# The last 256 columns of each output projection, row block by row block

### Which function is being tuned?

```python
def reference(x, ...):
    # block 1: h = rmsnorm(x, norm_pre); ... state-space, differential and memory attention -> y
    x = x + rmsnorm(y @ w_out, norm_post)
    # block 2: h = rms_norm(x, norm_g_2); ... gated convolution and gated linear attention -> y
    x = rms_norm(x + y @ w_out_2, final_g_2)
    # block 3: h = rmsnorm(x, ln_g) * (1 + scale) + shift; p = h @ w_in_3 + b_in_3
    #          ... mLSTM and sparse attention -> y
    return rmsnorm(x + gate * (y @ w_out_3), final_g_3)
```

### What was edited?

The fourth stage of each output projection is narrowed to 256 columns (1536 to 1791). The last 256 columns become stages ("wor", block, row block, half): their four weight slots stay in the ring while the four row blocks are gone through in turn, and the root, the scaling, the next block's root and the turn of a row block are placed between these passes. The turn is now a float32 matmul of x with a diagonal matrix of the row's reciprocal roots, in place of a scaled copy on ScalarE and a transpose. Gain and split go in halves of a row block. Three further edits are in block 3: the gate scan and its exponentials become stages of their own, later in the script; two waits there name the last turn; and the four ring slots of the compression weights are released one by one.

```diff
+TURN_BANKS = ((4, 5, 6, 7), (0, 1, 4, 5), (6, 7, 2, 0), (1, 4, 5, 6))
+def wo_columns(st):
+    if st[0] == "wor":
+        return slice(D - 256, D)
+    return slice(st[2] * NC, min((st[2] + 1) * NC, D - 256))
...
-    script += [tile("kvc", 0), ("turn", "gates", 0), tile("kvc", 1), ("mg_rows", 0), tile("kvc", 2), tile("kvc", 3), NZ[0], ("cmp", 0),
+    script += [tile("kvc", 0), ("turn", "gates", 0), tile("kvc", 1), ("mg_rows", 0), tile("kvc", 2), ("mg_scan", 0), tile("kvc", 3), ("mg_exp", 0), NZ[0], ("cmp", 0),
...
+                elif l % 8 == 7 and b == 1:
+                    mm.then_inc(s_cmp_used, 1)
...
-    K.slot_used["cmp"] = lambda st, sub: bk.filled(st, 1)
+    K.slot_used["cmp"] = lambda st, sub: (s_cmp_used, sub + 1) if sub < 3 else bk.filled(st, 1)
...
+            if kind == "in":
+                nc.vector.tensor_scalar(K.row_scale[blk][:, tt, :], K.ident[:, :], r, None, ALU.mult).then_inc(s_hn, 1)
...
+        def ending(blk, nxt):
+            out = lambda tt: [("rms", "out", blk, tt), ("final", blk, tt)]
+            row = lambda tt: [("wor", blk, tt, 0), ("wor", blk, tt, 1)]
+            if nxt is None:
+                return [st for tt in range(TT) for st in row(tt) + out(tt)]
+            rms = lambda tt: ("rms", "in", nxt, tt)
+            half = lambda tt, h: [("norm_gain", nxt, tt, h), ("norm_lo", nxt, tt, h)]
+            turn = lambda tt: ("norm", nxt, tt)
+            return row(0) + out(0) + [rms(0)] + row(1) + out(1) + \
+                [("wor", blk, 2, 0), turn(0)] + half(0, 0) + [rms(1), ("wor", blk, 2, 1)] + out(2) + half(0, 1) + \
+                [("wor", blk, 3, 0), turn(1)] + half(1, 0) + [rms(2), ("wor", blk, 3, 1)] + out(3) + \
+                [turn(2)] + half(1, 1) + half(2, 0) + [rms(3), turn(3)] + half(2, 1) + half(3, 0) + half(3, 1)
...
+                K.split_at[first, sub] = ("norm_gain", nxt, 2, 1)
...
-                            mm = nc.tensor.transpose(K.ps(st, k4)[:, j * P:(j + 1) * P],
-                                                     K.hn[:, hn_at[st] % 2, kk * P:(kk + 1) * P], K.ident[:, :])
+                            mm = nc.tensor.matmul(K.ps(st, k4)[:, j * P:(j + 1) * P], lhsT=X[:, tt, kk * P:(kk + 1) * P],
+                                                  rhs=K.row_scale[st[1]][:, tt, :], start=True, stop=True)
...
+                elif st[0] == "wor":
+                    _, blk, tt, half = st
+                    yhi, ylo = K.mix_parts[blk]
+                    key, rows, owner = st[0:2], slice(tt * P, (tt + 1) * P), ("wor", blk, 0, 0)
+                    if half == 0:
+                        bk.take(pe, key, tt)
+                    for sub in (2 * half, 2 * half + 1):
+                        if tt == 0:
+                            pe.wait_ge(s_lo, split_no[owner, sub] + 1)
+                        hi, lo = slot_view[owner, sub](ring_hi), slot_view[owner, sub](ring_lo)
+                        for j in range(4):
+                            kk = 4 * sub + j
+                            for m, (y, w) in enumerate(((yhi, hi), (yhi, lo), (ylo, hi))):
+                                mm = nc.tensor.matmul(K.ps(key, tt)[:, 0:256], lhsT=y[:, kk, rows], rhs=w[:, j, :],
+                                                      start=(kk == 0 and m == 0), stop=(kk == KT - 1 and m == 2),
+                                                      skip_group_check=True)
...
```

More of the change, by code:

```diff
@@ L859, in act_at_n, with act_wo_row @@
             nc.scalar.activation(oss, oss, ACT.Sqrt, scale=1.0 / DF_V, bias=K.eps[:, 0:1]).then_inc(s_ort, 1)
[L861 to L866, removed]
+    def act_wo_row(act, st, tt):
+        c = wo_columns(st)
+        act.wait_ge(*bk.filled(st, tt))
+        K.act_square(act, st, tt, ps(st, tt)[:, 0:c.stop - c.start])
+        act.wait_ge(K.s_sq, K.squared[0])
+        act.sem_inc(bk.free_sem(st, tt), 1)
+    K.act_wo_row[1] = act_wo_row
     def reduce_angle(vec, L, x, turns):
@@ L1246, in vec_at_o, with vec_wo_row @@
         vec.sem_inc(K.y_done, 1)
-    def vec_wo(vec, L, st):
-        n = st[2]
-        if n == 0:
+    def vec_wo_row(vec, L, st, tt):
+        if st[0:3] == ("wo", 1, 0) and tt == 0:
             vec.wait_ge(s_fg, 16)
[L1252 to L1255, removed]
+        vec.wait_ge(*bk.half_released(st, tt))
+        cols = wo_columns(st)
+        nc.vector.tensor_tensor(mix[:, tt, cols], ps(st, tt)[:, 0:cols.stop - cols.start], gain_post[:, cols],
+                                ALU.mult).then_inc(bk.free_sem(st, tt), 1)
+    K.vec_wo_row[1] = vec_wo_row
     def vec_final(vec, L, st):
@@ L1260, in vec_final @@
             vec.wait_ge(s_back, 16 * TT)
-            for i in range(TT):
-                vec.wait_ge(*bk.released(("wo", 1, 3), i))
+        vec.wait_ge(*bk.released(("wo", 1, 3), tt))
+        vec.wait_ge(*bk.released(("wor", 1), tt))
         nc.vector.scalar_tensor_tensor(X[:, tt, :], mix[:, tt, :], K.rstd_out[:, tt:tt + 1], X[:, tt, :], ALU.mult,
@@ L1287, in block1 @@
             powers=act_powers, rope_tab=act_rope_tab, sp_b=act_sp_b, sp_c=act_sp_c, sp_d=act_sp_d, vturn=act_vturn,
-            gelu=act_gelu, ych_parts=act_ych_parts, at_s=act_at_s, at_t=act_at_t, at_n=act_at_n, wo1=act_wo)
+            gelu=act_gelu, ych_parts=act_ych_parts, at_s=act_at_s, at_t=act_at_t, at_n=act_at_n)
     K.stage("vec", tile1=vec_tile, x_rstd=vec_x_rstd, x_parts=vec_x_parts, m_rstd=vec_m_rstd, m_turn=vec_m_turn, ss_1=vec_ss_1,
@@ L1291, in block1 @@
             scan=vec_scan, rope=vec_rope, ych_parts=vec_ych_parts, at_s=vec_at_s, at_w=vec_at_w, at_v=vec_at_v, at_n=vec_at_n,
-            at_o=vec_at_o, wo1=vec_wo, final1=vec_final)
+            at_o=vec_at_o, final1=vec_final)
     return script
@@ L1665, in vec_ss, with vec_wo_row @@
                                            r[:, h % 2, vt, :], ALU.mult, ALU.mult).then_inc(K.y_done, 1)
-    def vec_wo(vec, L, st):
-        n = st[2]
-        if n == 0:
+    def vec_wo_row(vec, L, st, tt):
+        c = wo_columns(st)
+        if st[0:3] == ("wo", 2, 0) and tt == 0:
             vec.wait_ge(s_back, 16 * TT)
[L1671 to L1674, removed]
+        vec.wait_ge(*bk.filled(st, tt))
+        xs = X[:, tt, c]
+        nc.vector.tensor_tensor(xs, ps(st, tt)[:, 0:c.stop - c.start], xs, ALU.add).then_inc(bk.free_sem(st, tt), 1)
+    K.act_wo_row[2], K.vec_wo_row[2] = K.act_wo_square, vec_wo_row
     def vec_final(vec, L, st):
@@ L1690, in block2 @@
     K.stage("pe", gla_gate=pe_gate, gla_kt=pe_kt, gla_u=pe_u, gla_o=pe_o, gla_ss=pe_ss)
-    K.stage("act", tile2=act_tile, gla_gate=act_gate, gla_kt=act_kt, gla_o=act_o, gla_ss=act_ss, wo2=K.act_wo_square)
-    K.stage("vec", tile2=vec_tile, gla_gate=vec_gate, gla_u=vec_u, gla_ss=vec_ss, wo2=vec_wo, final2=vec_final)
+    K.stage("act", tile2=act_tile, gla_gate=act_gate, gla_kt=act_kt, gla_o=act_o, gla_ss=act_ss)
+    K.stage("vec", tile2=vec_tile, gla_gate=vec_gate, gla_u=vec_u, gla_ss=vec_ss, final2=vec_final)
     K.wo_src[2] = (T["w_out_2"][0], yT)
@@ L2005, in block3 @@
     s_gate = K.sem("gate_rows_act")
+    s_cmp_used = K.sem("compression_slots_used")
     s_gatev = K.sem("gate_rows_vec")
@@ L2394, in act_mg_rows @@
         act.wait_ge(s_keep, 16 * TT)
-        act.wait_ge(s_hn_done, hn_done)
+        act.wait_ge(*bk.filled(("norm", 3, TT - 1), KT // 4 - 1))
         r = slice(0, M_H)
@@ L2401, in act_mg_rows, with act_mg_exp @@
         nc.scalar.activation(rf[r, :], rf[r, :], ACT.Ln, bias=1.0).then_inc(s_gate, 1)
+    def act_mg_exp(act, L, st):
+        r = slice(0, M_H)
         act.wait_ge(s_gatev, 1)
@@ L2543, in vec_mg_rows @@
         vec.wait_ge(s_keep, 16 * TT)
-        vec.wait_ge(s_hn_done, hn_done)
+        vec.wait_ge(*bk.filled(("norm", 3, TT - 1), KT // 4 - 1))
         L(nc.vector.tensor_scalar(rb[r, :], ps(st, "f")[r, :], fb[r, 0:1], 0.0, ALU.add, ALU.min))
@@ L2555, in vec_mg_rows, with vec_mg_scan @@
         nc.vector.tensor_tensor(ra[r, :], ps(st, "i")[r, :], rb[r, :], ALU.subtract).then_inc(bk.free_sem(st, "i"), 1)
-        vec.wait_ge(*bk.released(st, "i"))
+    def vec_mg_scan(vec, L, st):
+        r = slice(0, M_H)
+        vec.wait_ge(*bk.released(("mg_rows", 0), "i"))
         for c in range(M_NC):
@@ L2793, in act_wo_gate, with vec_wo_row @@
         nc.scalar.activation(gate_sb[:, n * NC:(n + 1) * NC], ps(st, "g"), ACT.Copy).then_inc(bk.free_sem(st, "g"), 1)
-    def vec_wo(vec, L, st):
-        n = st[2]
-        if n == 0:
+    def vec_wo_row(vec, L, st, tt):
+        c = wo_columns(st)
+        w = c.stop - c.start
+        if st[0:3] == ("wo", 3, 0) and tt == 0:
             vec.wait_ge(s_back, 16 * TT)
[L2799 to L2806, removed]
+        vec.wait_ge(*bk.released(("wo_gate", 3, min(st[2], 3) if st[0] == "wo" else 3), "g"))
+        vec.wait_ge(*bk.filled(st, tt))
+        t = K.work[:, tt * NC:tt * NC + w]
+        L(nc.vector.tensor_tensor(t, ps(st, tt)[:, 0:w], gate_sb[:, c], ALU.mult))
+        L.settle()
```

(161 more changed lines are left out.)

### What does the profiler show before the change?

How to read it: one execution, slowest core, us unless ns; L and a number is a source line. 1 busy time by engine, 2 the same in 40 slices (tenths; PEclk the granted TensorE clock), 3 DMA queues, 4 the chain that set the end, 5 groups by cost and what they waited for, 6 DMA issues and landing times.

```text
span 3058.4 us, 36911 instructions
## 1 busy us (share of the span) xinstructions
PE 2925.0 (96%) x14916; PEld 2366.6 (77%) x14916; DVE 1414.3 (46%) x2435; ACT 1057.2 (35%) x1740; POOL 302.3 (10%) x530
## 2 busy tenths in 40 slices
PE   7999999999988999999999977999999999999997
PEld 6788878888866888888887865777777776777786
DVE  5566634445234545545544234135444543443533
ACT  5223233453235333222223245235444542222321
POOL 5346044100000000000000000000000000000000
PEclk9999999999998999999999988999999999999999
DMA  7466455324334544465664332332222222222332
GB/s 187 113 173 126 105 118 124 101 83 166 97 109 131 151 145 131 145 186 173 189 181 159 97 116 62 82 91 69 72 67 70 69 76 69 62 62 76 128 98 105
DMA packets 440136, 349.05 MB, mean 114 GB/s; under 512 B 72352, under 2 KB 389984, under 8 KB 435744
## 3 DMA queue, kind: packets, MB, share of 16 engines
q1 hardware_dynamic: 406544, 241.86, 28.6%
q0 software_dynamic: 33424, 104.84, 11.9%
HBM read 322.78 MB, written 22.81 MB: 113 GB/s over the span
## 4 chain that ended last, share of the span: by engine, by line
PE 91%; DVE 4%; ACT 3%; issue 1%; DMA 0%; DVEq 0%; SPq 0%; ACTq 0%
PE bank L3265 56%; PE bank L3301 17%; PE bank L3275 3%; PE bank L2183 1%; PE bank L2234 1%; PE bank L2210 1%; PE bank L2255 1%; PE bank L589 1%; PE bank L584 1%; PE bank L2294 1%; PE bank L653 1%; PE bank L2152 1%; PE bank L506 1%; PE bank L2312 1%; PE bank L554 0%
## 5 line engine op out<-in xcount | busy, mean ns | idle before, releaser
L3392 DVE TENSOR_TENSOR ring_parts<-ring,ring_hi 128x1024 fp32r<-128x1024 f32 (+1 forms) x420 | 505.5, 1217 | 805.9 <-ACT ring_hi L3350 801.7
L3265 PE MATMUL bank<-A_parts,ring_hi 128*128 128x512 f32 (+1 forms) x1616 | 655.5, 406 | 24.8 <-DVE ring_parts L3392 17.8
L3350 ACT ACTIVATE ring_hi<-ring 128x1024 fp32r<-128x1024 f32 (+1 forms) x420 | 437.2, 1053 | 658.6 <-DMA ring<-in_w_in 347.3
L3265 PE MATMUL bank<-A_parts,ring_parts 128*128 128x512 f32 (+1 forms) x1616 | 637.1, 394 | 0.0
L3265 PE MATMUL bank<-X_parts,ring_hi 128*128 128x512 f32 (+1 forms) x1424 | 557.6, 392 | 0.0
L3265 PE MATMUL bank<-B_parts,ring_hi 128*128 128x512 f32 (+1 forms) x1272 | 503.9, 396 | 4.5 <-DVE X_parts L3380 4.5
L3265 PEld LDWEIGHTS bank<-A_parts,ring_hi 128*128 128x128 f32 (+1 forms) x1616 | 307.3, 190 | 100.6 <-issue 30.2
L3265 PEld LDWEIGHTS bank<-A_parts,ring_parts 128*128 128x128 f32 (+1 forms) x1616 | 306.7, 190 | 70.9 <-issue 0.6
L3265 PEld LDWEIGHTS bank<-X_parts,ring_hi 128*128 128x128 f32 (+1 forms) x1424 | 267.8, 188 | 57.3 <-issue 2.0
L3265 PE MATMUL bank<-B_parts,ring_parts 128*128 128x512 f32 (+1 forms) x784 | 305.8, 390 | 0.0
L3301 PE MATMUL bank<-ring_hi,A_parts 128*128 128x512 f32 x768 | 301.1, 392 | 1.6 <-issue 0.9
(11 more groups left out here) (507 smaller groups left out, 3322.6 us busy)
## 6 DMA issues: line engine op xcount, KB each, us to landing
ring<-in_w_in SPq DMA_DIRECT2D x288, 512.0 KB, 3.8
ring<-in_w_out SPq DMA_DIRECT2D x96, 512.0 KB, 3.7
work<-in_w_ada POOLq DMA_DIRECT2D x96, 512.0 KB, 4.7
ring<-in_w_in SPq DMA_DIRECT2D x48, 256.0 KB, 3.7
ring<-in_w_mem_kv SPq DMA_DIRECT2D x16, 512.0 KB, 4.2
x_keep<-X POOLq DMA_DIRECT2D x8, 1024.0 KB, 4.7
X<-x_keep POOLq DMA_DIRECT2D x8, 1024.0 KB, 10.2
X<-in_x SPq DMA_DIRECT2D x4, 1024.0 KB, 10.6
```

Of the source, the lines that this page charges most:

```text
L3265: mm = nc.tensor.matmul(K.ps(st)[0:w, 0:t["n"]], lhsT=wp[:, j, :], rhs=columns(ap, kk), start=first, stop=end)
L3350: nc.scalar.activation(slot_view[key](ring_hi), slot_view[key](ring), ACT.Copy).then_inc(s_hi, 1)
L3392: nc.vector.tensor_tensor(slot_view[key](ring_lo), slot_view[key](ring), slot_view[key](ring_hi), ALU.subtract).then_inc(s_lo, 1)
```

### What were the times without the change?

| what | value |
|---|---|
| median of three executions | 3064.72 us (3061.41 to 3065.34) |
| profiled execution, its own time | 3060.2 us |
| its span | 3058.4 us |
| busy TensorE / VectorE / ScalarE | 2925.0 / 1414.3 / 1057.2 us |
| mean granted TensorE clock | 0.969 |
| chain that ended last, by engine | PE 91%, DVE 4%, ACT 3% |
| chain, output projection (L3301) | 17% |

### What was predicted before the run?

TensorE was taken to bound the kernel nearly everywhere, except for waits in four places. Savings of 11 + 14 + 8 + 9 = 42 us gave a forecast of 3023 us, range 3006 to 3042.

### Did it help?

The kernel now needs 1.5% less time.

The changed kernel takes 3016.74 us (3015.7 to 3018.68) against 3063.06 us of the kernel before in the same comparison: ratio 0.9851, interval [0.9839, 0.9863], 46 us less. Its profiled execution took 3016.0 us with a span of 3014.2 us; the mean granted clock rose from 0.969 to 0.981.

The account below looks back on a forecast made before the run.

Parts of the forecast that it names:

- the four terms: Savings at the boundary of blocks 1 and 2, that of blocks 2 and 3, tail, block 3: 11 + 14 + 8 + 9 us.
- What the finer passes cost: Last projection stages: 256-column passes add 2.5 us per block, and reloading the fourth ring slot adds 2 us.
- Boundary of blocks 1 and 2: Between these blocks: passes with two turns end near 916 us, remaining row work near 934 against 945, 11 us saved.
- Boundary of blocks 2 and 3: Between these blocks, where ScalarE's work per row is longer: 14 us saved.
- by the same reckoning: At the boundary of blocks 2 and 3, the estimate made for blocks 1 and 2 was reused, giving 14 us.
- Tail: From 3037 us to the end: three rows' additions go under passes, about 12 us saved, 4.5 paid, 8 net.
- Block 3: At its start: gate scan moved and compression slots freed singly, waits of 7.23 and 6.55 us mostly go, 9 us.
- The named way to lose: Row passes starved to half clock: three stages of 46 us each become 92, about 3161 us; slower given 0.03.

### Why was the prediction right?

The forecast was 3023 us in a range of 3006 to 3042; 3016.7 us was measured. The direction and the mechanism were right. That the sum of the four terms, 42 us, came so near the measured 46 us is in part luck: three terms were put too high and one at half of what it was worth.

**Main cause.** Two things made the kernel 46 us faster. The first is that the root and scaling of three of the four row blocks now run while TensorE goes through the passes of the next, and that two of the four turns at each boundary stand between passes: about 27 us over the three ends of blocks (10.6, 10.2 and 5.9 us in the traces). With all passes run first and everything else kept, the kernel took 3054.3 us, 37.5 us more, and the three stretches were together 12 us longer than before the change (3.5, 2.7 and 5.9). The column split, the new form of the turn and the roots per row block gain nothing as a group, then, without the interleaving; no run takes them one by one. The second is in block 3's tiles, 18.8 us: two waits of TensorE for split weights are gone. With the gate scan put back ahead of the weight splits the kernel took 3025.0 us, 8.3 more; with the compression slots released together again it took 3025.3 us, 8.6 more.

**What the finer passes cost.** The prediction took 2.5 us for the passes and 2 us for the reload of the fourth ring slot, per block. In block 3, where no turn stands between the passes, the output projection took 191.6 us from its first matmul's start to its last's, in place of 187.1: 4.5 us paid, as forecast. Both pieces are seen: the wait for the reloaded slot was 2.2 us, and a 256-column pass cost 0.120 us, as read ahead of the change from other matmuls of that width.

**Boundary of blocks 1 and 2.** Forecast 11 us, measured 10.6. The end of the passes with two turns was put at 916 us and the tail behind them at 18; they were 917.15 and 18.5. The 18 us were an estimate from the old 41 us for four rows and not a sum of steps; among the 18.5 are a wait of 5.5 us and the last row's turn, which took 6.56 us at a granted clock of 0.58 where a turn between passes took 3.74.

**Boundary of blocks 2 and 3.** Forecast 14 us, measured 10.2. The step that failed is "by the same reckoning": it took the longer ScalarE work per row only as a larger saving, and not as work that must still be done behind the last pass. In the changed kernel ScalarE is busy 21.66 of the 23.40 us behind the last pass, and the chain runs along its gains (2.79 us for eight) and sums of squares (1.90 us). With one instruction of 512 columns in place of four of 128 there, which leaves three of four gains out, the boundary became 5.3 us shorter, and VectorE was then busy for 14.36 of the 15.30 us behind the last pass. The same 512 columns cost 1.40 us in four gains and 0.78 us in one, so about 0.2 us of each instruction doesn't depend on its columns (0.62/3, an estimate from these two rows). For one such instruction the Trainium skill (ScalarE: Activation LUTs, section "What ACT_TABLE_LOAD costs") gives 280 ns + 0.833 ns per column with one pointer operand and 93 ns for each further one, by which an estimate for 512 columns with both scale and bias as pointers is 0.80 us; the trace has 0.78 us.

**Tail.** Forecast 8 us, 12 saved less 4.5 paid; measured 5.9. The price was right, the saving was put too high. It was counted from 3037 us, where the old kernel's first row block was complete; the passes of the other rows ran on until 3039.1 us, and the first row's additions had started under them. Behind the last pass lay 19.3 us, now 9.0, so 10.3 us were saved.

**Block 3.** Forecast 9 us, measured 18.8: the largest mis-sized term. The prediction let two waits of TensorE at the start of block 3, 7.23 us behind the gate scan and 6.55 us behind the compression, "mostly go" and counted two thirds of them. They went wholly, 13.8 us, and with each went a stretch of slow matmuls behind it, 1.9 and 1.8 us: 96 matmuls at 0.250 us and 48 at 0.271 us became 0.230 and 0.234 us. That explains 17.5 of the 18.8 us; the rest is not traced to a cause, and the third edit there, the two waits that now name the last turn, was not tried alone.

**The named way to lose.** Row passes at half clock would have cost 138 us. They didn't: the passes ran at 0.120 us each, with the granted clock at 1.00 over block 1's (891.0 to 917.1 us), and the waits among them were at most 2.2 us.

### What carries over to other kernels?

When a stage ends for all rows at once and a chain of slower engines follows, finishing the last part of the stage row by row pays only if the chain's steps are also placed between the passes in every engine's queue: with the same finer passes all run first, the three stretches here were together 12 us longer than before. Price a removed wait by its length plus the slow matmuls behind it, for the two waits here a quarter more. Before counting a longer chain as a larger saving, add up what each engine of it must still do behind the last pass; here ScalarE's 21.66 us of a 23.40 us boundary set the limit.

### What did the runs show of the hardware?

A wait of 6.5 to 7.2 us at the start of block 3 left TensorE at the lower of its two clocks for a while: behind the first the granted clock was 0.92 over 24 us, and the 96 and 48 matmuls behind the two took 1.9 and 1.8 us more than without the wait. A turn of one row block behind a wait of 5.48 us took 6.56 us at a granted clock of 0.58, against 3.74 us between passes. At a boundary's end the first matmuls of 512 columns started 0.43 us apart behind a wait of 4.8 us, against 0.227 us in a long run at a granted clock of 1.00 (800 to 880 us, before the change). The Trainium skill (TensorE: Matmul & The Clock Gate, section "Wait — 56ns, not 53.3ns?") gives 426.7 ns at 1.2 GHz, which the trace bears out, and 215.7 ns at 2.4 GHz; the trace has 227 ns for this kernel's passes, and the measurement decides. Timeline of TensorE in the changed kernel, start us first:

```profile
1836.78 0.63 PE L3307 MATMUL bank<-A_parts,ring_parts 128*56 128x512 f32 x1
1837.21 0.63 PE L3307 MATMUL bank<-A_parts,ring_hi 128*56 128x512 f32 x1
```
